# A hybrid backbone step with 64 experts: the first modulation in two column halves, and another ending for the last pair of expert units

## What was changed

The first modulation is computed in two column halves, each with eight pieces of 0.5 MB (two runs of 512 columns to a row); the lower half of the transposed tokens is modulated after the first, and the first halves of the latent projections and of the first key/query block run between the pieces of the second. The rows of w_in are ordered anew so that a half of the contraction is a half of the channels, its loads are split accordingly, and three constant loads come later. The last pair has a loop body of its own, without the gather, the picks and the token copies for a next pair. The products of the sums with the gate move ahead of the last scatter, tile 0 on VectorE and tiles 1 and 2 on GpSimd; the blocks of the last scatter are then multiplied by the gate straight from PSUM, and added to the result in halves by VectorE and, for two of the six, by GpSimd. Outputs are stored in six halves.

```diff
         state1 = at("state1", 120, [P, 4, 2, GDV])
-        ada1 = at("ada1", 156, [P, 4, 2 * D])
+        ada1 = at("ada1", 156, [P, NC, 2, 512])
         ada2 = [at("ada2a", 156, [P, 2 * D]), at("ada2b", 179, [P, 2 * D])]
...
             w_ada = rows_pc(A["w_ada"][0], 6 * D)
-            for c in range(4):
-                sp.dma_start(ada1[:, c, :], w_ada[:, c, 0:2 * D]).then_inc(ada1_in[c], 16)
+            w_in = A["w_in"][0].rearrange("(c p) n -> p c n", p=P)
+            low, high = slice(0, NC // 2), slice(NC // 2, NC)
+            for h in range(2):
+                for c in range(NC):
+                    if h:
+                        sp.wait_ge(S["ada1_used"], c + 1)
+                    cols_ = w_ada[:, c, 0:2 * D].rearrange("p (j n) -> p j n", j=2)[:, :, h * 512:(h + 1) * 512]
+                    sp.dma_start(ada1[:, c], cols_).then_inc(ada1_in[c], 16)
+                if not h:
+                    load(w_mla[:, low], w_in[:, low, 1536:1984], "w_mla_in")
+            load(w_qk[:, low], w_in[:, low, 0:512], "w_qk_in")
+            load(w_mla[:, high], w_in[:, high, 1536:1984], "w_mla2_in")
+            load(w_qk[:, high], w_in[:, high, 0:512], "w_qk2_in")
             load(tconst[:], A["c_trunk"], "consts_in")
             load(rows[:], A["c_rows"].partition_broadcast(P), "consts_in")
             load(wgk[:], A["c_wgk"], "consts_in")
-            w_in = rows_pc(A["w_in"][0], 1984)
-            for c in range(4, NC):
-                sp.wait_ge(S["ada1_used"], c - 3)
-                sp.dma_start(ada1[:, c - 4, :], w_ada[:, c, 0:2 * D]).then_inc(ada1_in[c - 4], 16)
-            load(w_mla[:], w_in[:, :, 1536:1984], "w_mla_in")
-            load(w_qk[:], w_in[:, :, 0:512], "w_qk_in")
             load(krope[:, 3, :], A["cache_mla_krope"][0, 0], "cache_in")
             load(ckvn[:, 3, :], A["cache_mla_ckv"][0, 0], "cache_in")
             load(w_v[:], w_in[:, :, 512:1024], "w_v_in")
             load(w_g[:], w_in[:, :, 1024:1536], "w_g_in")
-            sp.wait_ge(S["ada1_used"], NC)
+            sp.wait_ge(S["ada1_used"], 2 * NC)
             load(w_uq[:], A["w_uq"][0].rearrange("(p c) n -> p c n", c=2), "w_u_in")
...
                     load_dn(half, experts)
-            sp.wait_ge(S["gather_done"], 4 * n_pairs + 4)
+            sp.wait_ge(S["gather_done"], 4 * n_pairs)
             sp.wait_ge(S["x1_out"], 16 * NT)
             sp.dma_start(x1b[:], x1_dram).then_inc(S["tail_in"], 16)
             for s in range(2):
                 sp.dma_start(gt2[:, s], mod_dram[3, s:s + 1].partition_broadcast(P)).then_inc(S["tail_in"], 16)
-            for t in range(NT):
-                sp.wait_ge(S["y_ready"], t + 1)
+            for k, (ready, count) in enumerate((("y_ready", 1), ("odd_ready", 1), ("y_ready", 2), ("odd_ready", 2), ("y_ready", 3), ("y_ready", 4))):
+                t, h = k // 2, slice(k % 2 * 512, (k % 2 + 1) * 512)
+                sp.wait_ge(S[ready], count)
                 dst = O["y_prompt"][0] if t == 0 else O["y_sample"][0, (t - 1) * P:t * P]
-                sp.dma_start(dst, x1b[:, t]).then_inc(S["y_out"], 16)
-            sp.wait_ge(S["y_out"], 16 * NT)
+                sp.dma_start(dst[:, h], x1b[:, t, h]).then_inc(S["y_out"], 16)
+            sp.wait_ge(S["y_out"], 32 * NT)
             sp.wait_ge(S["out_done"], 64)
...
             pe.wait_ge(S["bank0_zero"], 1)
-            for c in range(NC):
-                if c == 4:
-                    pe.wait_ge(S["consts_in"], 16)
-                    pe.wait_ge(S["xn_ready"], 1)
-                    for k in range(NC):
-                        if k >= 4:
-                            pe.wait_ge(S["xT_sb"], k - 3)
-                        for t in range(NT):
-                            last = nc.tensor.transpose(ps[:, 4 + k % 4, t * P:(t + 1) * P],
-                                                       x_sb[:, t, k::NC], ident)
-                        last.then_inc(S["xT_done"], 1)
-                pe.wait_ge(ada1_in[c % 4], 16 * (c // 4 + 1))
-                for n in range(4):
-                    last = mm(ps[32 * n:32 * n + 2, 0, :], silu_c[:, c, :], ada1[:, c % 4, n * 512:(n + 1) * 512], c == 0, c == NC - 1)
+
+            def ada1_piece(h, c):
+                pe.wait_ge(ada1_in[c], 16 * (h + 1))
+                for j in range(2):
+                    for q in range(2):
+                        r = 32 * (2 * j + q)
+                        last = mm(ps[r:r + 2, 4 * h, 0:256], silu_c[:, c, :], ada1[:, c, j, q * 256:(q + 1) * 256], c == 0, c == NC - 1)
                 last.then_inc(S["ada1_used"], 1)
-            pe.wait_ge(S["mod1_sb"], 1)
-            pe.wait_ge(S["xT_sb"], NC)
-            for c in range(NC):
-                for i in range(2):
-                    rows_ = ident[0:98, 32 * i:32 * i + 66].rearrange("p (j s) -> p j s", s=2)[:, 0::32, :]
-                    last = mm(ps[64 * i:64 * i + 64, 4, 4 * c:4 * c + 4], mod1[0:98, c::NC], rows_, True, True)
-            last.then_inc(S["modT_done"], 1)
-
-
-            pe.wait_ge(S["w_mla_in"], 16)
-
-            def token_rows(n, t, w):
-                o = open_proj(n)[:, 0:w.shape[2]]
-                for c in range(NC):
+            def mod_t(h):
+                pe.wait_ge(S["mod1_sb"], h + 1)
+                if h:
+                    pe.wait_ge(S["xT_sb"], NC)
+                for k in range(4):
+                    rows_ = ident[0:98, 32 * (k // 2):32 * (k // 2) + 66].rearrange("p (j s) -> p j s", s=2)[:, 0::32, :]
+                    last = mm(ps[:, 5, 16 * h + 4 * k:16 * h + 4 * k + 4], mod1[0:98, h, k % 2 * P:(k % 2 + 1) * P], rows_, True, True)
+                last.then_inc(S["modT_done"], 1)
+
+            def token_rows(n, t, w, cs=range(NC)):
+                o = (open_proj(n) if cs[0] == 0 else pbank(n))[:, 0:w.shape[2]]
+                for c in cs:
                     if n == "mla0":
                         pe.wait_ge(S["h_ready"], c + 1)
                     last = mm(o, hT[:, c, t * P:(t + 1) * P], w[:, c, :], c == 0, c == NC - 1)
-                last.then_inc(S["proj_done"], 1)
-
+                if cs[-1] == NC - 1:
+                    last.then_inc(S["proj_done"], 1)
+
+            def qk_rows(k, cs=range(NC)):
+                if cs[0] == 0 and k:
+                    pe.wait_ge(S["lr_sb"], NT)
+                o = (open_proj(f"qk{k}") if cs[0] == 0 else pbank(f"qk{k}"))[:, 0:TOK]
+                for c in cs:
+                    last = mm(o, w_qk[:, c, k * P:(k + 1) * P], hT[:, c, :], c == 0, c == NC - 1)
+                if cs[-1] == NC - 1:
+                    last.then_inc(S["proj_done"], 1)
+
+            for c in range(NC):
+                ada1_piece(0, c)
+            pe.wait_ge(S["consts_in"], 16)
+            mod_t(0)
+            pe.wait_ge(S["xn_ready"], 1)
+            for k in range(NC):
+                if k == 1:
+                    pe.wait_ge(S["mod_cols"], 1)
+                if k >= 4:
+                    pe.wait_ge(S["xT_sb"], k - 3)
+                for t in range(NT):
+                    last = nc.tensor.transpose(ps[:, 4 + k % 4, t * P:(t + 1) * P], x_sb[:, t, k * P:(k + 1) * P], ident)
+                last.then_inc(S["xT_done"], 1)
+            pe.wait_ge(S["w_mla_in"], 16)
+            first, second = range(NC // 2), range(NC // 2, NC)
+            pe.wait_ge(S["mod1_sb"], 1)
+            token_rows("mla0", 0, w_mla, first)
+            pe.wait_ge(S["xT_sb"], 5)
+            for c in range(3):
+                ada1_piece(1, c)
+            token_rows("mla1", 1, w_mla, first)
+            for c in range(3, 6):
+                ada1_piece(1, c)
+            token_rows("mla2", 2, w_mla, first)
+            for c in range(6, NC):
+                ada1_piece(1, c)
+            mod_t(1)
+            pe.wait_ge(S["w_qk_in"], 16)
+            qk_rows(0, first)
+            pe.wait_ge(S["w_mla2_in"], 16)
             for t in range(NT):
-                token_rows(f"mla{t}", t, w_mla)
-            pe.wait_ge(S["w_qk_in"], 16)
+                token_rows(f"mla{t}", t, w_mla, second)
+            pe.wait_ge(S["w_qk2_in"], 16)
             for k in range(4):
-                if k:
-                    pe.wait_ge(S["lr_sb"], NT)
-                o = open_proj(f"qk{k}")[:, 0:TOK]
-                for c in range(NC):
-                    last = mm(o, w_qk[:, c, k * P:(k + 1) * P], hT[:, c, :], c == 0, c == NC - 1)
-                last.then_inc(S["proj_done"], 1)
+                qk_rows(k, second if k == 0 else range(NC))
                 if k == 0:
                     pe.wait_ge(S["lr_sb"], NT)
                     o = open_misc("lrT")
                     for t in range(NT):
                         last = nc.tensor.transpose(o[0:32, t * P:(t + 1) * P], lrM[:, t, :], ident)
                     last.then_inc(S["misc_done"], 1)
-                    pe.wait_ge(S["bank4_zero"], 1)
                 ada()
...
                 i = 2 * p + half
+                end = p is n_pairs
                 pe.wait_ge(S["place_ready"], i + 1)
```

(168 more changed lines are left out.)

## What the kernel has to compute

```python
def adaln_layer(x, mod, lp, ...):            # context: 128 tokens, latents: 256 tokens, width 1024
    sh1, sc1, gt1, sh2, sc2, gt2 = jnp.split(mod, 6, axis=-1)
    h = rmsnorm(x, lp['g_norm1']) * (1 + sc1) + sh1
    mix, ... = token_mixers(h, lp, ...)      # begins with h @ lp['w_in']  (1024 x 1984)
    x = x + gt1 * mix
    h = rmsnorm(x, lp['g_norm2']) * (1 + sc2) + sh2
    return x + gt2 * moe(h, lp), ...

# mod = silu(c) @ w_ada + b_ada, w_ada 1024 x 6144, one row for the context, one for the latents
# moe: sigmoid router, top 8 of 64 experts for each token, experts of width 256, one shared expert
```

## Where the time went without the edit

| | |
|---|---|
| median of three runs | 856.54 us |
| profiled execution, its own time | 856.37 us |
| span of its trace | 854.5 us |
| PE busy | 809.0 us (95%) |
| DVE busy | 396.8 us (46%) |
| ACT busy | 140.5 us (16%) |
| POOL busy | 8.3 us (1%) |
| mean DMA rate | 301 GB/s |
| the chain that ended last | PE 87%, DVE 7%, DMA 3%, ACT 1%, issue 1% |

### One profiled run, no edit

The page is one execution under the profiler, slowest core; times in us unless marked ns, Lnnn a source line. Parts: engine busy times, 40 slices in busy tenths (PEclk is TensorE's granted clock), DMA queues, the critical chain, the costliest instruction groups (busy, mean ns, idle before and its releaser), DMA issues.

```text
span 854.5 us, 14663 instructions
## 1 busy us (share of the span) xinstructions
PE 809.0 (95%) x5589; PEld 423.0 (49%) x5589; DVE 396.8 (46%) x841; ACT 140.5 (16%) x289; POOL 8.3 (1%) x16
## 2 busy tenths in 40 slices
PE   3699999879999999999999999999999999999993
PEld 0355434556545645535545455355454554553552
DVE  1206485573787434443443344334434433443346
ACT  2122110210232201111111111111111111111110
POOL 0000001000000000000000000000000000000000
PEclk9799999989999999999999999999999999999998
DMA  9975445424402999989989989899899899898905
GB/s 352 396 289 185 177 147 197 197 74 163 182 26 69 424 368 366 402 349 387 381 350 395 376 345 419 349 375 392 354 384 379 350 402 371 344 420 352 375 0 196
DMA packets 41780, 257.62 MB, mean 301 GB/s; under 512 B 4572, under 2 KB 7004, under 8 KB 13472
## 3 DMA queue, kind: packets, MB, share of 16 engines
q1 hardware_dynamic: 41760, 257.35, 75.8%
HBM read 253.81 MB, written 3.52 MB: 301 GB/s over the span
## 4 chain that ended last, share of the span: by engine, by line
PE 87%; DVE 7%; DMA 3%; ACT 1%; issue 1%; SPq 0%; DVEq 0%; ACTq 0%
PE ps L508 85%; DMA ada<-in_w_ada 3%; PE ps L948 1%; DVE h L1529 0%; DVE h L1530 0%; DVE x1b L1764 0%; DVE acc L1763 0%; ACT sq L1112 0%; DVE probT L1436 0%; PE ps L783 0%; DVE x L1519 0%; DVE xtmp L1517 0%; DVE attn L1425 0%; DVE keyT L1403 0%; SPq L381 0%
## 5 line engine op out<-in xcount | busy, mean ns | idle before, releaser
L508 PE MATMUL ps<-raw_gu,xs 128*32 128x512 f32 x2048 | 225.6, 592 | 0.0
L508 PEld LDWEIGHTS ps<-raw_gu,xs 128*32 128x32 f32 x2048 | 66.5, 110 | 152.6 <-issue 152.6
L1733 DVE TENSOR_TENSOR acc<-acc,ps 128x512 f32<-128x512 f32 x198 | 120.9, 679 | 0.8 <-PE ps L508 0.8
L508 PE MATMUL ps<-raw_dn,ast 128*32 128x512 f32 x1024 | 116.5, 595 | 0.0
L508 PE MATMUL ps<-ys,place 128*128 128x512 f32 x396 | 107.9, 409 | 1.4 <-DVE ys L1726 1.4
L508 PE MATMUL ps<-pick,h2h 128*128 128x256 f32 x408 | 98.6, 283 | 0.9 <-issue 0.9
L508 PE MATMUL ps<-pick,h2l 128*128 128x256 f32 x408 | 98.6, 283 | 0.0
L1718 DVE SCALAR_TENSOR_TENSOR act_a<-ps,small,sil 128x256 f32<-128x256 f32 x32 | 15.5, 484 | 176.9 <-ACT sil L1174 176.9
L508 PEld LDWEIGHTS ps<-ys,place 128*128 128x128 f32 x396 | 69.6, 189 | 41.1 <-issue 26.8
L508 PEld LDWEIGHTS ps<-pick,h2h 128*128 128x128 f32 x408 | 78.2, 192 | 2.3 <-issue 1.7
L508 PEld LDWEIGHTS ps<-pick,h2l 128*128 128x128 f32 x408 | 78.2, 192 | 0.6
(11 more groups left out here) (283 smaller groups left out, 632.7 us busy)
## 6 DMA issues: line engine op xcount, KB each, us to landing
raw_gu<-in_w_exp_gate SPq DMA_DIRECT2D x64, 1024.0 KB, 8.5
raw_gu<-in_w_exp_up SPq DMA_DIRECT2D x64, 1024.0 KB, 10.8
raw_dn<-in_w_exp_down SPq DMA_DIRECT2D x64, 1024.0 KB, 8.1
ada<-in_w_ada SPq DMA_DIRECT2D x8, 1024.0 KB, 10.2
ada2a<-in_w_ada SPq DMA_DIRECT2D x8, 1024.0 KB, 4.6
ada2b<-in_w_ada SPq DMA_DIRECT2D x8, 1024.0 KB, 4.7
w_out<-in_w_out SPq DMA_DIRECT2D x1, 4096.0 KB, 13.0
w_qk<-in_w_in SPq DMA_DIRECT2D x1, 2048.0 KB, 19.6
```

What stands on the lines that cost most here:

```text
L508: return nc.tensor.matmul(out, l, r, start=first, stop=last)
L1733: V.tensor_tensor(a, a, ps[:, 4 + (6 * half + k) % 4, :], ALU.add).then_inc(S["acc_done"], 1)
```

## Timing with the edit

The kernel now needs 1.0% less time.

The kernel now takes 848.86 us (median of 4 runs, 846.58 to 848.97) against 856.68 before: a ratio of 0.9899, with a 95% interval of 0.9876 to 0.9922. That is 7.8 us faster, half of what was forecast, and outside the range.

A forecast was written before the change was run, and what follows sets the result against it. The prediction took TensorE's instruction stream to bound the kernel, with DMA engines the limit at the start. Start 7, end 9, less 1 for fetching gave about 15 us saved: 841.5 us, range 836.5 to 847.5.

The forecast's parts named there:

- The dropped gather: Last pair: its down projection starts behind a gather for a pair that doesn't exist; dropping it saves about 6.3 us.
- The ending: After the last full sums: GpSimd needs 12.8 us, releasing the last output; the end, gather included, comes 8.9 us earlier.
- The start: Up to ada2a: TensorE ready near 51 us, but DMA engines limit and ada2a lands near 56; gain about 7 us.
- A microsecond for fetching the separate loop body: Last pair: its separate loop body costs perhaps a microsecond of fetching, subtracted from the gain.

## Afterwards

### Why the prediction was wrong

The change made the kernel 7.8 us faster (856.68 to 848.86), where 15 were forecast. The main cause of the gain is the gather that the last pair no longer does: in the traces its removal takes 6.3 us out of the path ahead of the last down projection, and 6.8 us lie between the kernel with the new start alone (853.59 us) and the one that also drops the gather and keeps the old ending (846.76). The earlier start of the trunk adds 2.8 us, and the new ending costs 1.7 us more than the old one. Against the forecast the ending, the gather apart, is 4.3 us short (2.6 were to be gained) and the start 4.2 (7 were); a microsecond set aside for fetching was not paid.

- **The dropped gather: right.** The forecast was that the last down projection would follow the activations at once and save 6.3 us. From the last pair's first up projection to its last down projection it was 30.15 us before and 23.83 after: 6.32 us.
- **The ending: wrong, and in sign.** The forecast took 1.28 us for each 512 columns on GpSimd, about 0.65 us for each half-width operation on VectorE, and let both run side by side, with GpSimd's last addition to release the last output: 17.3 us from the last down projection to the end instead of 19.9. It is 21.6. The step that failed is that the two engines run side by side. GpSimd ended at 841.60, and VectorE, whose work on tile 0 ahead of the scatter had no term in the sum, only at 844.55. VectorE's product and addition of tile 0, the first of the three token tiles, with both operands in SBUF, took 3.44 and 3.24 us; with GpSimd's work left out they took 1.22 each, and the stretch 15.4 us. The rows show turns rather than sharing: GpSimd's product ends at 829.43, VectorE's 1.08 us later at 830.51, GpSimd's addition 2.20 us after that at 832.71, VectorE's addition 1.08 us after that. With VectorE's order changed so that its product began 0.93 us after an operation of GpSimd, the product took 2.52 us and again ended 1.08 us after that operation. In the changed kernel VectorE's operations that read one operand from PSUM kept their 0.69 us beside GpSimd's additions. The Trainium skill's page "SBUF — State Buffer", section "Who interferes with whom", states that a VectorE instruction with two SBUF inputs contends with a GpSimd instruction that reads SBUF, and that the port pair they share is an exclusive lock. The traces agree: 3.44 us beside GpSimd, 1.22 without.
- **What the new ending costs without GpSimd: not in the sum.** Multiplying the sums and the last scatter by the gate separately turns nine full-width equivalents on the engines (six half additions, three products, three additions) into twelve (three products and three additions ahead, then six half products and six half additions). With all of them on VectorE the stretch took 21.3 us; with the old ending behind the same last pair it took 19.9, and the kernel 846.76 us. The three more are 3.7 us at 1.22 each, and only tile 0's two, 2.4 us, run ahead of the last scatter, where with the old ending VectorE idles 1.20 and 1.03 us. VectorE ended 18.73 us after the start of the last down projection, with the old ending 16.89; of these 1.84 us 0.48 came back behind VectorE's end, where the last store is half as large. GpSimd's help then won back nothing: 21.6 us with it. The forecast had counted GpSimd's operations as taken off VectorE, without asking whether the old form needed them.
- **The late, slow scatter: a symptom.** TensorE idled 6.2 us and ran the last scatter at the lower clock, in 5.48 us instead of 3.06. With the subtraction that it waits for moved ahead, the scatter began 4.6 us sooner, the first products from its result came at 836.59 instead of 836.60, and the time, 847.75 us against 848.86, stayed within the spread of the executions: VectorE's time set the end.
- **The start: the mechanism right, the size not.** The forecast was that the transfers would limit it, with the first piece of the second modulation stage (ada2a) there near 56 us and TensorE ready near 51, so 7 us. TensorE waits for ada2a indeed, but until 60.33 (63.37 before), which is 3.0 us of gain; the start alone made the kernel take 853.59 us. Two terms were mis-sized. First, the bytes ahead of ada2a are the same, but not their rate: halves of the columns make rows of 2 KB, and these came at about 385 GB/s where the 8 KB rows had come at 413 to 429. With the same halves laid out in rows of 8 KB, two pieces to a transfer, TensorE came to ada2a at 57.11 without waiting for it, and the kernel took 844.66 us. The number of transfers was halved with it, but large transfers in short rows, 1.8 to 2 MB each, had come at 384 GB/s in the kernel before too. The Trainium skill's page "DMA: Bandwidth & Descriptors", section "Why small descriptors are slow (HBM only)", gives a fixed cost of about three cycles for each packet, beside beats of 32 bytes; by that a row of 2 KB loses some 4.5% and one of 8 KB 1.2% (estimates). The traces agree in the direction, with a larger difference: 385 GB/s is some 8% below 420. Second, TensorE was ready at 58.75, not 51. The transposes, which had run inside the wait for the conditioning, now stand behind its first half and take 4.85 us, so the projections began at 29.17 instead of 25; the matmuls of the second half's pieces (1.48, 1.48 and 1.04 us), which were hidden in the wait for transfers, now stand among the projections, and so does the turning of the second half's rows, 1.5 us. Against this, the 48 matmuls of the latent projections took 18.89 us instead of 19.93: before, the first of them ran at a granted clock of 0.50 (39 to 41 us), the lower of the two levels, after waits for transfers and for VectorE; with the change the clock was 1.00 from 21.4 to 63.4 us.
- **A microsecond for fetching the separate loop body: not seen.** No row had given this term. From the down projection to the next pair's up projection it is 3.46 us before (801.01 to 804.47) and 3.45 at the new loop's entry (798.23 to 801.68).

What is not shown: no run parts the longer rows from the halved number of transfers, and of the 4.2 us between the medians of that run and the change (844.66 against 848.86) the traces show 3.2 at ada2a and 1.9 at the last down projection.

### What to carry to other kernels

Before handing elementwise work to GpSimd, look at what VectorE does at that moment: here its operations with both operands in SBUF took turns with GpSimd's (3.44 us instead of 1.22), and those with one in PSUM did not (0.69). Splitting (a + b)·g into a·g + b·g pays only for as much of the extra work as fits into idle time; count it first. When a load is cut into column halves to start sooner, its rows get shorter: here TensorE came to the next stage 3.2 us sooner once the layout in DRAM was cut as well. Work that used to hide in a wait has to be counted again.

### What the runs showed of the hardware that had not been expected

The two engines in turn cost more than GpSimd's slower pace (2.37 us against 1.22 for the same shape): 2.0 to 2.2 us on top of 1.22 for VectorE, 0.8 to 1.0 on top of 2.37 for GpSimd.

Loads in rows of 2 KB came at about 385 GB/s where rows of 8 KB came at some 420, and transfers of 1.8 to 2 MB in such short rows were no faster (384).

The last scatter ran at a granted clock of 0.50 through all of its 5.48 us after 6.20 us of idle; after 1.43 us, in the kernel before, the clock was 1.00 and the scatter took 3.06, and after 1.51 to 1.95 us of idle, in the three kernels without GpSimd's work in the ending, it took 3.00 to 3.01.
